# RWKV loop: low-rank widening products as three single passes on row halves into two banks; delta loop with its transposed copies made by TensorE again

## The chip, the cores and the metric

The kernel runs on one core of one Trainium2 chip. The metric is the device time of one execution in microseconds (us); a change of the median by more than 0.3% (17 us) is what a measurement of this kernel can tell from no change. PE is TensorE, DVE VectorE, ACT ScalarE, POOL GpSimd, SP the queue that issues most DMAs.

## The reference

One step of a four-layer diffusion backbone, width 1024, on 512 latent and 128 context tokens (640 columns in all, kept with features on partitions). Layers 0 and 3 mix tokens with a bidirectional RWKV-7 scan, layer 1 with attention, layer 2 with a bidirectional gated DeltaNet; each is followed by an MLP and layer norms. What the change touches:

```python
# RWKV mixer, per direction e
lw    = tanh(xw @ w1[e])                      # (tokens, 64): "low" decay part
decay = f(w0[e] + lw @ w2[e])                 # widened to 1024 channels
la    = xa @ a1[e]                            # (tokens, 64)
a     = sigmoid(a0[e] + la @ a2[e])           # widened
g     = sigmoid(xg @ g1) @ g2                 # rank 128, widened, no direction
# DeltaNet, per head, direction and chunk of 64 tokens
tmat  = inverse(eye + low)                    # unit lower triangular 64 x 64
```

The three widening products (`@ w2`, `@ a2`, `@ g2`) are the low-rank products. In both mixers the triangular inverse of each chunk is found by five doubling levels of small products.

## The kernel before

Everything is written by hand: each engine runs its own fixed program, in order, and the engines wait for each other on semaphores. The RWKV loop is `rwkv_heads` (run for layers 0 and 3), the delta loop `delta_heads` (layer 2).

**The RWKV loop.** It works on 8 pairs of heads (128 channels each). Each pair has 5 slots of chunks, each slot 5 levels, so a pair takes 25 steps, numbered q0 to q24; the level is q modulo 5. While slot t is inverted, slot t-1 runs the state chain and slot t+1 is prepared; in the same 25 steps the prologue of the next pair (rates, keys, gates) and the epilogue of the last pair are done in pieces. At one level PE does `times_inverse` (8 matmuls, L1695), DVE masks the result (L2025), PE does `next_inverse` (L1706), DVE transposes what it left (L2042) and ACT copies the untransposed form (L1617); the next level's L1695 needs the transposed form, L1706 the copied form. Behind L1706 in PE's order stand, at levels 1 and 2, 24 token matmuls (L1683), at level 0 products (L1669), and last the prologue or epilogue piece of that step.

All prologue and epilogue pieces go through one PSUM bank, `m_bank`, in turn: PE waits until the piece before is taken out (`m_free`), writes, and raises `m_ps`; ACT or DVE takes it out. The low-rank products are ten pieces per pair: rate at q1 to q4 and in-context rate (`icl`) at q7, q8, q10, q11 (one direction e, which sits on one half of the 128 rows, and one half h of 320 columns each; L1812, taken out by ACT with a tanh, L1565 and L1570), gate at q22 and q23 (128 rows, 320 columns; L1826, L1593). Each is one f32 matmul; the trace has two records for an f32 matmul. Elsewhere the kernel splits f32 operands into an upper and a lower part of type F32R and sums three single passes (upper x upper, upper x lower, lower x upper), as in the large projections (L377).

The first pair's prologue runs ahead of all inverses, when PE has little else.

**The delta loop.** It has 4 pairs of heads of 25 steps with the same levels. `times_inverse` is L3099, the mask L3469, `next_inverse` L3110, the DVE transposes L3486 (levels 0 to 3) and L3483 (the first form, once a slot), the ACT copy L3007. DVE and ACT run the next pair's convolution, normalisation and masks between these; PE has head products (L3060, L3069, L3086, L3126, L3141, L3157, L3166, L3173) and pieces such as sums (L3182), which share `p_bank`. L3086 waits until ACT has scaled the values out of that bank (L3036).

Of the kernel before, what the change touches and what calls it, by code (L numbers as in the profile page):

```python
# [27 lines left out]
P = 128  # L28
# [1323 lines left out]
def rwkv_heads(nc, g, j, low, first_slab, MODS):  # L1352

    turn, mod_turn = pieces_before(MODS)
    names = ["in_loaded:2", "rk_loaded", "v_turned", "cols_loaded", "coefs", "squared", "k_guess", "k_root", "rate_plus", "scanned",
# [7 lines left out]
    with buffers(nc) as (sb, banks), phase(nc, *names) as s:  # L1363
        rk, vv = sb("r_k", 2, T), sb("v_both", 2, 2, T)
        hw, s0, sout = sb("head_w", 2, 3 * P), sb("s0", 2, 2 * C), sb("sout", 2, 2 * C)
# [21 lines left out]
        prod_bank, (y_bank, xt_bank, c_bank, o_bank, m_bank) = (lambda b: (b[0:2], b[2:7]))(banks(7))  # L1387
# [7 lines left out]
        halves = (slice(0, HALF), slice(HALF, T))  # L1395
        blocks_at = (slice(0, 3 * P), slice(3 * P, T))
# [18 lines left out]
        with nc.Block() as block:  # L1415
# [55 lines left out]
            def _(pool):  # L1471
# [23 lines left out]
                def prologue(i, q):  # L1495
                    p = i % 2
                    if q == 1:
                        pool.wait_ge(s["k_guess"], 2 * i + 2)
                        root(nkr, nk, newton_k, wide, s["k_root"], i)
                    for e, when in enumerate((3, 5)):  # L1500
                        if q == when:
                            pool.wait_ge(s["m_free"], turn[i - 1, Q_RATE[2 * e + 1]] + 1)
                            nc.gpsimd.tensor_scalar(ld[:, e, :], ld[:, e, :], 1.0, None, ALU.add).then_inc(s["rate_plus"], 1)
# [42 lines left out]
            def _(act):  # L1546
# [4 lines left out]
                def prologue(i, c, q):  # L1551
# [6 lines left out]
                    for e in range(2):  # L1558
                        for h in range(2):
                            if q == Q_RATE[2 * e + h]:  # L1560
                                act.wait_ge(s["m_ps"], turn[c, q] + 1)
                                if i >= 1:
                                    act.wait_ge(s["scanned"], 2 * i)
                                out = both_ways(ld[:, e, :])[e][:, halves[h]]
                                nc.scalar.activation(out, m_bank[:, 0:HALF], ACT.Tanh, bias=half[:, i, e:e + 1],  # L1565
                                                     scale=0.5).then_inc(s["m_free"], 1)
                            if q == Q_ICL[2 * e + h]:
                                act.wait_ge(s["m_ps"], turn[c, q] + 1)
                                out = both_ways(bk[:, p, 0, e, :])[e][:, halves[h]]
                                nc.scalar.activation(out, m_bank[:, 0:HALF], ACT.Tanh, bias=half[:, i, 2 + e:3 + e],  # L1570
                                                     scale=0.5).then_inc(s["m_free"], 1)
                    for e, (when_in, when_inv, when_key) in enumerate(((6, 7, 9), (8, 9, 12))):
# [11 lines left out]
                        if q == when_key:  # L1584
                            act.wait_ge(s["m_free"], turn[c, Q_ICL[2 * e + 1]] + 1)
                            nc.scalar.activation(bk[:, p, 1, e, :], bk[:, p, 0, e, :], ACT.Identity, bias=ka2[:, i, 1:2],
                                                 scale=ka2[:, i, 0:1]).then_inc(s["key_gain"], 1)
                    for h in range(2):
                        if q == Q_GATE[h]:
                            act.wait_ge(s["m_ps"], turn[c, q] + 1)  # L1590
                            if i >= 2:
                                act.wait_ge(s["y_done"], i - 1)
                            nc.scalar.copy(gate[:, p, halves[h]], m_bank[:, 0:HALF]).then_inc(s["m_free"], 1)  # L1593
# [15 lines left out]

                act.wait_ge(s["cols_loaded"], 32)  # L1610
# [38 lines left out]
            def _(pe):  # L1649
# [149 lines left out]
                def prologue(i, c, q):  # L1799
# [6 lines left out]
                    for m, when in enumerate((Q_RATE, Q_ICL)):  # L1806
                        for e in range(2):
                            for h in range(2):
                                if q == when[2 * e + h]:
                                    er = rows[e]  # L1810
                                    pe.wait_ge(s["m_free"], turn[c, q])
                                    nc.tensor.matmul(m_bank[:, 0:HALF], hw[er, p, m * P:(m + 1) * P], low[er, m, halves[h]],  # L1812
                                                     start=True, stop=True).then_inc(s["m_ps"], 1)
                    for h in range(2):
# [9 lines left out]
                        if q == Q_GATE[h]:  # L1824
                            pe.wait_ge(s["m_free"], turn[c, q])
                            nc.tensor.matmul(m_bank[:, 0:HALF], hw[:, p, 2 * P:3 * P], low[:, 2, halves[h]], start=True,  # L1826
                                             stop=True).then_inc(s["m_ps"], 1)
# [71 lines left out]
            def _(dve):  # L1899
                dve.wait_ge(s["cols_loaded"], 32)  # L1900
# [802 lines left out]
def delta_heads(nc, g):  # L2703
# [6 lines left out]
             "lt_raw", "lt_ready", "x0t_ready", "x0_copied", "y_ps", "y_ready", "xt_ps", "x_copied", "xt_copied",  # L2710
             "chain_y", "tmp_out", "chain_v", "v_new", "chain_s", "s_ready", "o_ps", "o_out",
             "o_sum", "o_squares", "y_guess", "y_root", "z_tanh", "z_ready", "y_half", "y_done", "p_ps", "p_free"]
    with buffers(nc) as (sb, banks), phase(nc, *names) as s:
# [20 lines left out]
        p_bank, y_bank, xt_bank, c_bank, o_bank, *h_bank = banks(7)  # L2734
# [36 lines left out]
        with nc.Block() as block:  # L2771
# [174 lines left out]
            def _(act):  # L2946
# [100 lines left out]
            def _(pe):  # L3047
# [41 lines left out]

                def times_inverse(t, level):  # L3090
# [12 lines left out]
                def next_inverse(t, level):  # L3103
# [3 lines left out]
                    x = x_in(level)  # L3107
                    for u in range(4):
# [111 lines left out]
                for t, level, c, q in positions():  # L3220
# [22 lines left out]
                    if level == 4:  # L3243
                        if chains(t):
# [15 lines left out]
            def _(dve):  # L3260
# [204 lines left out]
                for t, level, c, q in positions():  # L3465
# [15 lines left out]
                    if level == LEVELS - 1 and prepares(t):  # L3481
# [218 lines left out]
```

## Time and profile before

| | |
|---|---|
| median of three runs | 5779.91 us (5773.89 to 5789.08) |
| profiled execution, time | 5780.33 us |
| its span, first to last instruction | 5778.4 us |
| mean granted TensorE clock (share of 2.4 GHz) | 0.927 |
| busy: PE, DVE, ACT, POOL | 5059.4, 2608.5, 1664.2, 586.4 us |
| RWKV loops | about 449 to 1168 us and 4426 to 5145 us of the span |
| delta loop | about 3050 to 3560 us |

A row of the timeline gives start, duration, engine, line, operation, output <- input, shape and the number of merged instructions; in brackets the engine's idle time before it and what ended it. PEld is the weight load that belongs to a matmul.

### The profile page before, as it was taken

To read this page: it belongs to the slowest core of one execution; us is meant where nothing else is said; L and a number is where in the kernel's file an instruction comes from. 1 tells how busy PE (TensorE), PEld (TensorE's weight loads), DVE (VectorE), ACT (ScalarE), POOL (GpSimd) and SP (SyncE) were. 2 spreads that over 40 slices of the span, in tenths; PEclk is the share of its full clock that TensorE was granted. 3 is DMA by queue.
4 is the path that set the end of the run, shared out by engine and by line. 5 is a ranking of instruction groups with operands and counts; after the bars stand their busy time and mean duration, and the time that the engine had idled before them with its cause. 6 is when DMAs were issued, how large, how long until landed. Compare 5 with 4: busy or idle time off the path is not lost. (4 is left out here: it accounts for less than half of the span.)

```text
span 5778.4 us, 132403 instructions
## 1 busy us (share of the span) xinstructions
PE 5059.4 (88%) x58464; PEld 4554.8 (79%) x58464; DVE 2608.5 (45%) x4834; ACT 1664.2 (29%) x3367; POOL 586.4 (10%) x1105
## 2 busy tenths in 40 slices
PE   6897999969997888998977887899878999978997
PEld 2686887869997678997876676899767788778997
DVE  0514666634333464333325644433362666644333
ACT  1222323232223453222322222322232332323222
POOL 0002333200000000000002221000001333310000
PEclk8997999989998899999988877999988999989998
DMA  9571000012211201220321111122022000011221
GB/s 379 204 280 50 15 25 26 6 60 88 73 66 44 52 31 56 77 73 30 123 94 48 42 36 63 59 73 80 30 100 74 17 22 25 15 57 59 73 76 44
DMA packets 99209, 410.86 MB, mean 71 GB/s; under 512 B 18091, under 2 KB 33835, under 8 KB 68974
## 3 DMA queue, kind: packets, MB, share of 16 engines
q1 hardware_dynamic: 87158, 376.71, 18.9%
q10 hardware_dynamic: 11520, 26.22, 1.2%
q8 instruction: 437, 7.16, 0.5%
q14 instruction: 94, 0.77, 0.0%
HBM read 358.20 MB, written 39.44 MB: 69 GB/s over the span
## 5 line engine op out<-in xcount | busy, mean ns | idle before, releaser
L377 PE MATMUL bank<-src_hi,ring_hi 128*128 128x320 f32 x4032 | 937.2, 314 | 156.7 <-DVE ring_lo L358 59.8
L377 PE MATMUL bank<-src_lo,ring_hi 128*128 128x320 f32 x4032 | 928.2, 312 | 0.0
L377 PE MATMUL bank<-src_hi,ring_lo 128*128 128x320 f32 x4032 | 926.9, 311 | 0.0
L377 PEld LDWEIGHTS bank<-src_hi,ring_hi 128*128 128x128 f32 x4032 | 681.3, 191 | 184.0 <-issue 174.0
L377 PEld LDWEIGHTS bank<-src_lo,ring_hi 128*128 128x128 f32 x4032 | 683.8, 190 | 0.0
L377 PEld LDWEIGHTS bank<-src_hi,ring_lo 128*128 128x128 f32 x4032 | 682.7, 190 | 0.0
L718 ACT ACTIVATE stage<-bank 128x320 f32<-128x320 f32 x512 | 196.1, 435 | 1444.9 <-PE bank L377 1444.9
L369 DVE TENSOR_TENSOR ring_lo<-ring,ring_hi 128x2048 fp32r<-128x2048 f32 x178 | 407.6, 2290 | 408.5 <-ACT ring_hi L365 407.6
L377 PE MATMUL bank<-hidden_hi,ring_hi 128*128 128x320 f32 x2048 | 473.4, 313 | 0.0
L377 PE MATMUL bank<-hidden_lo,ring_hi 128*128 128x320 f32 x2048 | 471.2, 312 | 0.0
L377 PE MATMUL bank<-hidden_hi,ring_lo 128*128 128x320 f32 x2048 | 470.5, 311 | 0.0
L762 DVE TENSOR_TENSOR delta<-delta,stage 128x640 f32<-128x640 f32 x128 | 105.7, 826 | 664.4 <-ACT stage L718 664.4
L377 PEld LDWEIGHTS bank<-hidden_lo,ring_hi 128*128 128x128 f32 x2048 | 346.8, 190 | 0.0
L377 PEld LDWEIGHTS bank<-hidden_hi,ring_lo 128*128 128x128 f32 x2048 | 346.5, 190 | 0.0
L377 PEld LDWEIGHTS bank<-hidden_hi,ring_hi 128*128 128x128 f32 x2048 | 346.5, 190 | 0.0
L365 ACT CAST ring_hi<-ring 128x2048 fp32r<-128x2048 f32 x178 | 339.6, 1908 | 14.5 <-ACT stage L2563 4.5
L1617 ACT COPY h<-bank 128x256 f32<-128x256 f32 x320 | 119.3, 373 | 760.1 <-DVE h L2042 760.1
L1695 PEld LDWEIGHTS bank<-h 64*64 64x64 f32 x6400 | 220.6, 136 | 135.7 <-DVE h L2042 77.4
L1706 PE MATMUL bank<-h,y 64*64 64x64 f32 x6400 | 270.7, 224 | 57.0 <-DVE y L2025 52.1
L757 DVE TENSOR_TENSOR stage<-stage 128x640 f32<-128x640 f32 x128 | 105.7, 826 | 457.1 <-ACT stage L718 457.1
L1695 PE MATMUL bank<-h 64*64 64x64 f32 x6400 | 273.8, 225 | 27.3 <-DVE h L2042 27.2
L1706 PEld LDWEIGHTS bank<-h,y 64*64 64x64 f32 x6400 | 222.2, 136 | 85.7 <-DVE y L2025 85.4
(402 smaller groups left out, 7784.4 us busy)
## 6 DMA issues: line engine op xcount, KB each, us to landing
ring<-w_mlp SPq DMA_DIRECT2D x128, 1024.0 KB, 4.9
mod_ring<-w_mod SPq DMA_DIRECT2D x48, 2048.0 KB, 9.6
ring<-rw_wrkv SPq DMA_DIRECT2D x22, 1024.0 KB, 6.4
rkv<-stage ACTq DMA_DIRECT2D x48, 320.0 KB, 2.2
ring<-dn_win SPq DMA_DIRECT2D x15, 1024.0 KB, 5.1
r_k<-rkv SPq DMA_DIRECT2D x32, 320.0 KB, 3.5
dn_proj<-stage ACTq DMA_DIRECT2D x32, 320.0 KB, 2.2
src<-mixed SPq DMA_DIRECT2D x24, 320.0 KB, 7.4
```

The lines of the kernel that those rows point to most:

```text
L365: self.nc.scalar.copy(self.hi[:, n % 2], self.raw[:, n % 2]).then_inc(self.s["wh_ready"], 1)
L369: self.nc.vector.tensor_tensor(self.lo[:, n % 2], self.raw[:, n % 2], self.hi[:, n % 2].bitcast(F32), ALU.subtract).then_inc(self.s["wl_re ...
L377: last = self.nc.tensor.matmul(acc[h][:, 0:HALF], wt[:, n % 2, k, m * P:(m + 1) * P], x[:, k, h * HALF:(h + 1) * HALF], start=first and q ...
L718: last = nc.scalar.activation(stage[:, u % 2, h * HALF:(h + 1) * HALF], acc[u % DEEP][h][:, 0:HALF], ACT.Relu if u < NB else ACT.Copy)
L757: link(nc.vector.tensor_tensor(row, row, row, ALU.mult))
L762: nc.vector.tensor_tensor(delta[:, u - NB, :], delta[:, u - NB, :], row, ALU.add).then_inc(s["added"], 1)
L1617: nc.scalar.copy(flat(xx[:, level % 2, 1, :, :]), four(xt_bank)).then_inc(s["xt_copied"], 1)
L1695: last = nc.tensor.matmul(y_bank[hr, u * C:(u + 1) * C], lt[hr, t % 2, u, :], x[hr, 0, u, :], start=True, stop=True)
L1706: last = nc.tensor.matmul(xt_bank[hr, u * C:(u + 1) * C], y[hr, u, :], x[hr, 1, u, :], start=True, stop=True)
```

## The change

The pieces q of the prologue become fewer: rate at q1 and q2, `icl` at q7 and q8, gate at q22. A piece of rate or `icl` now holds both directions of one column half: six F32R matmuls, three for each direction, the directions in turn, direction 0 into `m_bank` and direction 1 into a new bank `m_bank2`; ACT takes out two tanh results before it raises `m_free` once. The gate piece holds both column halves, one in each bank, six matmuls on 128 rows. The split parts are new buffers: `low` is split once per call (upper copy on ACT, difference on DVE, 3 x 640 columns each, before their other work), the weights of each pair on POOL at q0 (copy and difference, 384 columns each). DVE, ACT and POOL waits that named the old pieces name the new ones.

In the delta loop the DVE transposes L3486 and L3483 go. PE makes the transposed form as a second product (`x_bank`, 8 matmuls at levels 0 to 3 ahead of the old eight), ACT copies it and then the other; the first form is transposed by 8 matmuls with the identity (`first_inverse`, at level 4) and copied by ACT.

```diff
-Q_KSUM, Q_RATE, Q_KNORM, Q_ICL = 0, (1, 2, 3, 4), (5, 6), (7, 8, 10, 11)
+Q_KSUM, Q_RATE, Q_KNORM, Q_ICL = 0, (1, 2), (5, 6), (7, 8)
-Q_BONUS, Q_GATE = (18, 19), (22, 23)
+Q_BONUS, Q_GATE = (18, 19), (22,)
 # rwkv_heads, POOL
+                    if q == 0:
+                        pool.wait_ge(s["in_loaded"][p], 48 * (i // 2 + 1))
+                        if i >= 2:
+                            pool.wait_ge(s["m_ps"], turn[i - 3, Q_GATE[0]] + 1)
+                        nc.gpsimd.tensor_copy(hw_hi[:, p, :], hw[:, p, :]).then_inc(s["hw_upper"], 1)
+                        pool.wait_ge(s["hw_upper"], i + 1)
+                        nc.gpsimd.tensor_tensor(hw_lo[:, p, :], hw[:, p, :], hw_hi[:, p, :].bitcast(F32),
+                                                ALU.subtract).then_inc(s["hw_lower"], 1)
 # ACT
+                        if q == Q_ICL[h]:
+                            act.wait_ge(s["m_ps"], turn[c, q] + 1)
+                            for e in range(2):
+                                out = both_ways(bk[:, p, 0, e, :])[e][:, halves[h]]
+                                last = nc.scalar.activation(out, two_banks[e][:, 0:HALF], ACT.Tanh, bias=half[:, i, 2 + e:3 + e], scale=0.5)
+                            last.then_inc(s["m_free"], 1)
...
+                nc.scalar.copy(low_hi[:, :, :], low[:, :, :]).then_inc(s["low_upper"], 1)
                 act.wait_ge(s["cols_loaded"], 32)
 # PE
-                                    nc.tensor.matmul(m_bank[:, 0:HALF], hw[er, p, m * P:(m + 1) * P], low[er, m, halves[h]],
-                                                     start=True, stop=True).then_inc(s["m_ps"], 1)
+                                if m == 0 and h == 0:
+                                    pe.wait_ge(s["low_lower"], 1)
+                                    pe.wait_ge(s["hw_lower"], i + 1)
+                                for n, (wt, x) in enumerate(((hw_hi, low_hi), (hw_hi, low_lo), (hw_lo, low_hi))):
+                                    for e, er in enumerate(rows):
+                                        last = nc.tensor.matmul(two_banks[e][:, 0:HALF], wt[er, p, m * P:(m + 1) * P], x[er, m, halves[h]],
+                                                                start=(n == 0), stop=(n == 2))
+                                last.then_inc(s["m_ps"], 1)
...
+                    if q == Q_GATE[0]:
+                        pe.wait_ge(s["m_free"], turn[c, q])
+                        for n, (wt, x) in enumerate(((hw_hi, low_hi), (hw_hi, low_lo), (hw_lo, low_hi))):
+                            for h in range(2):
+                                last = nc.tensor.matmul(two_banks[h][:, 0:HALF], wt[:, p, 2 * P:3 * P], x[:, 2, halves[h]],
+                                                        start=(n == 0), stop=(n == 2))
+                        last.then_inc(s["m_ps"], 1)
 # delta_heads, ACT
+                    if level == LEVELS - 1 and prepares(t):
+                        act.wait_ge(s["x0_ps"], t + 2)
+                        nc.scalar.copy(flat(x0[:, 0, :, :]), four(x_bank)).then_inc(s["x0_copied"], 1)
                     if inverts(t):
                         if level < LEVELS - 1:
-                            act.wait_ge(s["x_copied"], (LEVELS - 1) * t + level + 1)
+                            act.wait_ge(s["x_ps"], (LEVELS - 1) * t + level + 1)
+                            nc.scalar.copy(flat(xx[:, level % 2, 0, :, :]), four(x_bank)).then_inc(s["x_copied"], 1)
+                            act.wait_ge(s["xt_ps"], LEVELS * t + level + 1)
                             nc.scalar.copy(flat(xx[:, level % 2, 1, :, :]), four(xt_bank)).then_inc(s["xt_copied"], 1)
 # PE
+                def first_inverse(n):
+                    pe.wait_ge(s["x0t_ready"], n + 1)
+                    for u in range(4):
+                        for hr in rows:
+                            last = nc.tensor.matmul(x_bank[hr, u * C:(u + 1) * C], x0[hr, 1, u, :], i64[hr, :], start=True, stop=True)
+                    last.then_inc(s["x0_ps"], 1)
...
+                    if level < LEVELS - 1:
+                        for u in range(4):
+                            for hr in rows:
+                                last = nc.tensor.matmul(x_bank[hr, u * C:(u + 1) * C], x[hr, 1, u, :], y[hr, u, :],
+                                                        start=True, stop=True)
+                        last.then_inc(s["x_ps"], 1)
 # DVE
-                    if level == LEVELS - 1 and prepares(t):
-                        dve.wait_ge(s["x0t_ready"], t + 2)
-                        nc.vector.transpose(flat(x0[:, 0, :, :]), flat(x0[:, 1, :, :])).then_inc(s["x0_copied"], 1)
-                    if level < LEVELS - 1 and inverts(t):
-                        dve.wait_ge(s["xt_ps"], LEVELS * t + level + 1)
-                        nc.vector.transpose(flat(xx[:, level % 2, 0, :, :]), four(xt_bank)).then_inc(s["x_copied"], 1)
```

## Rows read from the trace of the kernel before

**Rows 1.** Windows: first RWKV loop, delta loop, a projection; busy PE, PEld, DVE, ACT, POOL; PEclk.

```profile
569.00:1160.00 591.00, 550.99 (x13218) 477.48 (x13218) 385.08 (x909) 175.43 (x464) 177.29 (x300) 1.00 0.06 18
...
3050.00:3550.00 500.00, 407.00 (x6048) 349.68 (x6048) 269.17 (x658) 135.88 (x416) 120.04 (x268) 0.84 0.14 35
1450.00:1500.00 50.00, 50.00 (x343) 50.00 (x342) 18.00 (x19) 10.74 (x17) 0.00 (x0) 1.00 0.25 85
```

**Rows 2.** Timeline, RWKV loop, one pair's q1 (a level with token matmuls).

```profile
762.78 0.25 POOL L1486 TENSOR_SCALAR newton_k<-nk 128x10 f32<-128x10 f32 x1 [12.92 <-DVE nkr L1946]
...
763.83 0.45 DVE L2042 STREAM_TRANSPOSE h<-bank 128x256 f32<-128x256 f32 x1
...
764.42 0.80 PE L1812 MATMUL bank<-low,head_w 64*128 64x320 f32 x2
...
765.15 0.68 PE L1695 MATMUL bank<-h 64*64 64x64 f32 x16
...
765.66 0.40 PE L1767 MATMUL bank<-tok 64*64 64x64 f32 x8
```

**Rows 3.** Timeline, the same pair's q3 (level 3, no token matmuls).

```profile
769.21 1.83 POOL L1503 TENSOR_SCALAR ld<-ld 128x640 f32<-128x640 f32 x1 [0.26 <-ACT ld L1565]
...
770.22 0.80 PE L1812 MATMUL bank<-low,head_w 64*128 64x320 f32 x2
770.34 0.45 DVE L2042 STREAM_TRANSPOSE h<-bank 128x256 f32<-128x256 f32 x1 [0.45 <-PE bank L1706]
770.83 0.37 ACT L1617 COPY h<-bank 128x256 f32<-128x256 f32 x1 [1.70 <-DVE h L2042]
...
770.96 0.68 PE L1695 MATMUL bank<-h 64*64 64x64 f32 x16
771.10 0.53 ACT L1565 ACTIVATE ld<-bank,half 128x320 f32<-128x320 f32 x1
```

**Rows 4.** Timeline, the same pair's q4 and q11.

```profile
772.58 1.45 DVE L1960 TENSOR_TENSOR_SCAN gc<-const,ld 128x640 f32<-128x640 f32 x1
...
773.48 0.80 PE L1812 MATMUL bank<-low,head_w 64*128 64x320 f32 x2
...
797.18 1.12 DVE L1973 TENSOR_TENSOR bt_kt<-bt_kt,r_k 128x640 f32<-128x640 f32 x1
...
797.39 0.80 PE L1812 MATMUL bank<-low,head_w 64*128 64x320 f32 x2
```

**Rows 5.** Timeline of PE, attention: two f32 products on row halves, two banks.

```profile
2064.59 1.13 PE L2228 MATMUL scores<-kt,qkv 64*128 64x512 f32 x4
2065.55 0.39 PE L2231 MATMUL scores<-kt,qkv 64*128 64x128 f32 x4
2065.87 0.49 PE L2244 MATMUL probs_t<-diag,probs 128*128 128x128 f32 x2
```

**Rows 6.** Timeline, start of the first RWKV loop, ACT and PE.

```profile
455.28 0.83 ACT L1549 ACTIVATE sq<-r_k,hcols 128x640 f32<-128x640 f32 x1 [8.65 <-DMA r_k<-rkv]
...
459.53 1.43 PE L1812 MATMUL bank<-low,head_w 64*128 64x320 f32 x2 [0.36 <-ACT nk L1557]
461.57 1.43 PE L1812 MATMUL bank<-low,head_w 64*128 64x320 f32 x2 [0.62 <-ACT ld L1565]
```

**Rows 7.** Waits in the delta loop: who for whom, us, times, longest.

```profile
PE bank L3099 <- DVE xx L3486: 41.0, 65, 1.6
...
ACT xx L3007 <- DVE xx L3486: 317.3, 80, 14.7
```

**Rows 8.** Timeline, delta loop, one pair's q2 and q3.

```profile
3182.09 0.68 PE L3110 MATMUL bank<-xx,y 64*64 64x64 f32 x16
...
3182.89 0.45 DVE L3486 STREAM_TRANSPOSE xx<-bank 128x256 f32<-128x256 f32 x1 [0.20 <-PE bank L3110]
...
3183.40 0.68 PE L3099 MATMUL bank<-xx,lt 64*64 64x64 f32 x16 [0.62 <-DVE xx L3486]
...
3186.23 0.68 PE L3110 MATMUL bank<-xx,y 64*64 64x64 f32 x16 [1.56 <-DVE y L3469]
```

More of the change, by code:

```diff
@@ L1364, in rwkv_heads @@
         rk, vv = sb("r_k", 2, T), sb("v_both", 2, 2, T)
+        low_hi, low_lo = (sb(n, 3, T, dt=F32R) for n in ("low_hi", "low_lo"))
+        hw_hi, hw_lo = (sb(n, 2, 3 * P, dt=F32R) for n in ("head_w_hi", "head_w_lo"))
         hw, s0, sout = sb("head_w", 2, 3 * P), sb("s0", 2, 2 * C), sb("sout", 2, 2 * C)
@@ L1584, in prologue @@
                         if q == when_key:
-                            act.wait_ge(s["m_free"], turn[c, Q_ICL[2 * e + 1]] + 1)
+                            act.wait_ge(s["m_free"], turn[c, Q_ICL[1]] + 1)
                             nc.scalar.activation(bk[:, p, 1, e, :], bk[:, p, 0, e, :], ACT.Identity, bias=ka2[:, i, 1:2],
                                                  scale=ka2[:, i, 0:1]).then_inc(s["key_gain"], 1)
[L1588 to L1593, printed above, removed]
+                    if q == Q_GATE[0]:
+                        act.wait_ge(s["m_ps"], turn[c, q] + 1)
+                        if i >= 2:
+                            act.wait_ge(s["y_done"], i - 1)
+                        for h in range(2):
+                            last = nc.scalar.copy(gate[:, p, halves[h]], two_banks[h][:, 0:HALF])
+                        last.then_inc(s["m_free"], 1)
                 def epilogue(i, c, q):
@@ L1806, in prologue @@
                     for m, when in enumerate((Q_RATE, Q_ICL)):
[L1807 to L1811, printed above, removed]
-                                    nc.tensor.matmul(m_bank[:, 0:HALF], hw[er, p, m * P:(m + 1) * P], low[er, m, halves[h]],
-                                                     start=True, stop=True).then_inc(s["m_ps"], 1)
+                        for h in range(2):
+                            if q == when[h]:
+                                pe.wait_ge(s["m_free"], turn[c, q])
[7 more added lines that the diff above has]
+                                last.then_inc(s["m_ps"], 1)
                     for h in range(2):
@@ L1823, in prologue @@
                                              stop=True).then_inc(s["m_ps"], 1)
[L1824 to L1827, printed above, removed]
+                    if q == Q_GATE[0]:
+                        pe.wait_ge(s["m_free"], turn[c, q])
+                        for n, (wt, x) in enumerate(((hw_hi, low_hi), (hw_hi, low_lo), (hw_lo, low_hi))):
+                            for h in range(2):
+                                last = nc.tensor.matmul(two_banks[h][:, 0:HALF], wt[:, p, 2 * P:3 * P], x[:, 2, halves[h]],
+                                                        start=(n == 0), stop=(n == 2))
+                        last.then_inc(s["m_ps"], 1)
                 def epilogue(i, c, q):
@@ L1899, in _ @@
             def _(dve):
+                dve.wait_ge(s["low_upper"], 1)
+                nc.vector.tensor_tensor(low_lo[:, :, :], low[:, :, :], low_hi[:, :, :].bitcast(F32), ALU.subtract).then_inc(s["low_lower"], 1)
                 dve.wait_ge(s["cols_loaded"], 32)
@@ L2733, in delta_heads @@
         vtok = spare[:, 2560:3584].rearrange("p (r u c) -> p r u c", r=2, u=4)
-        p_bank, y_bank, xt_bank, c_bank, o_bank, *h_bank = banks(7)
+        p_bank, y_bank, x_bank, xt_bank, c_bank, o_bank, *h_bank = banks(8)
         rows = [slice(0, C), slice(C, P)]
@@ L3243, in _ @@
                     if level == 4:
+                        if prepares(t):
+                            first_inverse(t + 1)
                         if chains(t):
```

28 lines of the change are left out of this document (12 added, 16 removed).

## The prediction

> **What bounds the kernel now.** I read the page's windows first, for the stages. A projection fills PE without a break; one window of it shows 343 matmuls in 50 us, so a single pass of 320 columns costs 0.146 us there [rows 1]. The first RWKV loop has PE busy 551 of 591 us at granted clock 1.00, DVE 385, ACT 175, POOL 177; the delta loop has PE busy 407 of 500 us, at a mean granted clock of 0.84 [rows 1]. So in the RWKV loop PE's own instructions are nearly the whole time, and in the delta loop PE waits for others in a fifth of it. The chain of waits from the last instruction back ends in the closing norm and says nothing of these loops, so I went to the timeline, step by step.
>
> In the RWKV loop each step is a ring: products, mask, products, transpose, next step. What a low-rank product costs depends on what stands beside it. At q1, 24 token matmuls follow the second inverse product; the transpose ends at 763.83 + 0.45 = 764.28, before the low-rank product starts at 764.42, and the next inverse product follows it at 765.15 [rows 2]. The 0.73 us between lie on the path in full. At q3 nothing else follows: the product at 770.22 runs beside the transpose, which ends at 770.79, and the next inverse product starts at 770.96 [rows 3]. In the delta loop PE starts 0.06 us after a transpose's end (3182.89 + 0.45 = 3183.34 to 3183.40) [rows 8]; with that, q3 could have gone on at 770.85, and the product costs 0.11.
>
> **RWKV loop, what goes.** I price one pair's 25 steps; seven pairs of each of the two loops are prepared inside the loop, so 14 of them.
> - q4: the product at 773.48 goes. DVE's scan, which the next mask stands behind, ends at 772.58 + 1.45 = 774.03; the mask is wanted about 0.73 after its product's start, at 774.21. All 0.73 is saved [rows 4].
> - q11: the product at 797.39 goes, but DVE multiplies until 798.30, where the mask would be wanted at 797.39 + 0.73 = 798.12. 0.18 of 0.73 stays: 0.55 saved [rows 4]. q10 has a product of the same form behind a level's other matmuls and a DVE multiply too: 0.55 again.
> - q3 and q23 (both level 3): 0.11 each, 0.22 [rows 3].
>
> **What stays, in three passes.** The question is whether the two row halves run at once. The attention shows f32 products of just this form, two row halves into two banks: the pair with 512 columns takes 2065.55 - 2064.59 = 0.96 us, that with 128 columns 0.32 [rows 5]. The slope is 0.64 / 384 = 1.67 ns a column for both, while the single product of 320 columns at q1 takes 0.73. Two together thus cost about what one does. Three passes instead of an f32 product's four (my reading of 0.146 us against 1.67 x 320 = 0.53) give 0.40 us; the rest of the 0.73, 0.20, is the fixed cost of starting and leaving the group, and stays. That makes 0.60. If weight loads set the pace (four in 0.32 us, 0.08 each [rows 5], six here) it is 0.48 + 0.20 = 0.68. I take 0.64 between: q1, q2 and q7 save 0.09 each, 0.27 together, and q8, beside a transpose, 0.09. If the halves do not overlap it is 6 x 0.146 + 0.20 = 1.08, a loss of 0.35 at each of the four.
> - Gate at q22: six passes on all rows, nothing to overlap, 0.88 + 0.20 = 1.08 for 0.73: 0.35 lost.
>
> Sum of a pair: 0.73 + 0.55 + 0.55 + 0.22 + 0.27 + 0.09 - 0.35 = 2.06 us; times 14, 28.8. Without overlap: 0.73 + 1.10 + 0.22 - 5 x 0.35 = 0.30, times 14, 4. With 0.60 a piece: about 31.
>
> **What is added beside.** ACT takes two tanh of 0.53 each at q1, q2, q7, q8. It sat idle 1.70 us before its copy at q3 [rows 3], so one more tanh fits: nothing; if that slack were gone, 4 x 0.53 x 14 = 30 us. POOL's two split instructions at q0 have 384 columns; 640 columns take it 1.83 [rows 3], so about 2.2 for both, in the 12.92 us that POOL waits before the root at q1 [rows 2]: nothing; without that cover the root would be late, and the key norm at q5 behind it. The split of `low` takes ACT and DVE one pass of 1920 columns each at the loop's start; by 1.45 us for DVE's 640 [rows 4] at most 4.4 us on DVE, and ACT waits 8.65 us there for a load [rows 6]. The first product starts at 459.53, ten us after the loop's first instructions: nothing, at worst 4 us a loop.
>
> The first pair's prologue has products one by one, 2.04 us from one to the next (459.53 to 461.57), PE at its lower clock level [rows 6]. Four pieces of 2.04 become two of about 2.4 (1.07 for three passes at that level, 0.4 fixed, two tanh): 3.4 saved for rates, as much for `icl`. But DVE's serial work follows, and starts when the first direction's key is there, only slightly earlier. I take 1.5 us a loop, 3 in all (0 to 6).
>
> **Delta loop, what goes back.** PE gets 80 second products and 20 identity products, each like an inverse product: 765.66 - 765.15 = 0.51 us [rows 2]. DVE loses 100 transposes of 0.45, ACT gains 100 copies of 0.37 (L1617 [rows 3]).
> - At levels 0 to 2 PE now stands still while DVE transposes: 41.0 us in 65 waits, 0.63 each [rows 7]. The old product, now second, fills that gap, and the copy that the next level needs takes 0.37 instead of 0.45. I give 12 such steps a pair: 12 x 0.08 = 1.0 gained.
> - At level 3 other pieces (sums, spreads) follow at four of five steps, and the added product is on the path: 4 x 0.51 = 2.0 lost.
> - The identity product at level 4 is on the path where PE is gapless, in about three of five slots: 1.5 lost.
> - DVE no longer queues a transpose ahead of its convolution work. At q3 PE waits 1.56 us for a mask that stands behind that work [rows 8]; 0.45 of it goes. I count some four such steps a pair, up to 0.7 where masks also delayed the transpose: 2.0 gained.
>
> A pair is 0.5 slower, four pairs 2 us. The ends: all 100 products on the path, 51 us lost; or PE's waits for transposes gone and nothing exposed, 41 us gained. Of the clock I take nothing: the delta loop's mean is 0.84, lower after sparse stretches, and more work in the gaps could hold it higher, or the same work at the lower level could cost twice.
>
> **Sum** against the profiled execution's 5780.33 us (its span 5778.4, and the three runs' median 5779.91, are the same within 0.04%): -28.8 - 3 + 2 = -29.8, so 5750.5 us, say 5750.
>
> **Rivals.**
> 1. *The row halves do not overlap for single passes.* Against it stand the f32 pairs [rows 5]; for it, that no F32R pair on row halves is in the trace. -4 - 3 + 2 = -5: 5775, no change that can be told.
> 2. *The delta loop warms up.* With its gaps filled, PE keeps the full clock in stretches that now run at half. At 0.84 a third of the 500 us is at the lower level; if a quarter of that time is won back, 0.25 x 160 = 40, by chance the same as all transposes' waits gone: 5710. For it: the gaps of 0.63 us [rows 7]; against: sparse work such as sums stays.
> 3. *ACT's queue becomes the delta loop's ring.* The handoff that starts each next level moves from DVE to ACT, behind ACT's scalings, tanh and squares. It decides when the 80 handoffs come 0.6 us late on average: 48 us, against some 31 gained elsewhere, 5797, slower than before. Against it: ACT sat idle 317.3 us ahead of its 80 copies, 4.0 each [rows 7]. The Trainium skill, TensorEngine Tiling (Array Packing), section PSUM Bottleneck, warns that packing matmuls speeds up TensorE but not the emptying of PSUM, which may become the bottleneck; by that rule the time would go the way of this rival, 5797, and the idle time just quoted is why I do not follow it.
> 4. *The delta loop loses a part*, half of its added work exposed: +25 instead of +2, 5773, no change.
>
> **Chances.** Forecast (5735 to 5762) 0.58; rival 2 0.12; rival 1 0.13; rival 4 0.09; rival 3 0.08. Faster by over 0.3% (below 5763; 17 us is about what a measurement of this kernel tells from no change): 0.70; within it 0.22; slower 0.08. The range leaves out rival 3 and the far half of rival 2: 5712 to 5782.
>
> **What would show it.** After the change, groups of six F32R products at q1 and q2 that start 0.6 to 0.7 us before the next inverse product: right; about 1.1: rival 1. At q4 and q11 the next inverse product follows the level's other matmuls at once, and 25 steps take some 2 us less. In the delta loop the wait of `times_inverse` for a handoff should nearly vanish, now ended by ACT; if it stays at 0.6 or grows, rival 3. A delta loop shorter by tens of us with a granted clock near 0.95 is rival 2. The prediction is wrong if the RWKV loops shorten by much less than 15 us each, or if the delta loop moves by more than 20.

## The result, and the profile after

The changed kernel takes 5691.70 us in the median of four runs (5688.65 to 5694.39), beside 5783.33 us (5773.89 to 5789.08, four runs) of the kernel before: ratio 0.9843, 95% interval 0.9826 to 0.9860. It is 91.6 us faster, where 29.8 were forecast, and lies 20 us under the range. Its profiled execution spans 5691.5 us.

Line numbers after the change: the RWKV mask is L2048, `times_inverse` L1709, `next_inverse` L1720, the low-rank products L1829, the gate L1846; in the delta loop the mask is L3512, `times_inverse` L3134, the second product L3146, the old one L3151, the identity product L3122, the ACT copies L3033 and L3035.

The stages first. Windows of the kernel before, from the first to the last matmul of the first RWKV loop, the delta loop and the second RWKV loop (columns as in [rows 1]):

```profile
456.90:1192.20 735.30, 660.14 (x15007) 562.70 (x15008) 455.67 (x1045) 211.90 (x544) 219.59 (x368) 0.95 0.06 18
3019.50:3587.10 567.60, 437.93 (x6208) 377.12 (x6208) 291.77 (x709) 147.79 (x437) 137.01 (x320) 0.80 0.15 39
4434.50:5162.60 728.10, 652.92 (x15007) 557.58 (x15008) 455.36 (x1045) 211.96 (x544) 219.57 (x368) 0.96 0.06 18
```

The same three stretches after:

```profile
465.60:1172.20 706.60, 619.93 (x15088) 554.82 (x15088) 451.93 (x1045) 208.17 (x544) 231.30 (x384) 0.96 0.06 19
3003.50:3523.30 519.80, 433.89 (x7808) 381.44 (x7808) 252.25 (x609) 183.55 (x537) 139.81 (x320) 0.90 0.16 43
4372.50:5076.60 704.10, 617.42 (x15087) 552.15 (x15088) 451.89 (x1045) 208.10 (x544) 231.27 (x384) 0.97 0.06 19
```

The loops lost 28.7, 47.8 and 24.0 us, 100.5 in all; the span lost 86.9. The other 13.6 lie in code that is the same: 8.7 ahead of the first loop, 4.5 in the attention; both stretches differ as much between executions of unchanged code. In the delta loop TensorE's granted clock rose from 0.80 to 0.90, over stretches that hold the first pair's sparse prologue too.

Timeline of after, q1 of a pair, to be held against [rows 2]:

```profile
754.24 0.45 DVE L2065 STREAM_TRANSPOSE h<-bank 128x256 f32<-128x256 f32 x1
...
754.82 0.41 PE L1829 MATMUL bank<-low_hi,head_w_hi 64*128 64x320 f32 x2
...
755.07 0.31 PE L1829 MATMUL bank<-low_lo,head_w_hi 64*128 64x320 f32 x2
...
755.21 0.31 PE L1829 MATMUL bank<-low_hi,head_w_lo 64*128 64x320 f32 x2
...
755.45 0.68 PE L1709 MATMUL bank<-h 64*64 64x64 f32 x16
755.57 0.94 ACT L1576 ACTIVATE ld<-bank,half 128x320 f32<-128x320 f32 x2
```

Each of the three rows of L1829 holds two matmuls, one of each direction, started together. The group takes 0.63 us to the next inverse product (754.82 to 755.45), in place of 0.73.

Timeline of after, q3 to q4, against [rows 3, 4]:

```profile
677.92 0.45 DVE L2065 STREAM_TRANSPOSE h<-bank 128x256 f32<-128x256 f32 x1 [0.45 <-PE bank L1720]
...
678.42 0.68 PE L1709 MATMUL bank<-h 64*64 64x64 f32 x16 [0.55 <-DVE h L2065]
...
679.15 0.42 DVE L2048 TENSOR_TENSOR y<-bank,table 128x256 f32<-128x256 f32 x1 [0.78 <-PE bank L1709]
...
680.05 1.45 DVE L1983 TENSOR_TENSOR_SCAN gc<-const,ld 128x640 f32<-128x640 f32 x1
...
680.61 0.40 PE L1795 MATMUL bank<-h,sa 64*64 64x64 f32 x8
...
680.84 0.63 PE L1709 MATMUL bank<-h 64*64 64x64 f32 x16
...
681.52 0.42 DVE L2048 TENSOR_TENSOR y<-bank,table 128x256 f32<-128x256 f32 x1
```

At q3 no product stands beside the transpose, and the next inverse product starts 0.05 us after its end. At q4 the inverse product follows the level's other matmuls at once, and the next mask comes 2.37 us after the last one (679.15 to 681.52).

Timeline of after, the gate at q22: six passes over all rows, 1.07 us to the next inverse product.

```profile
741.44 0.56 PE L1846 MATMUL bank<-low_hi,head_w_hi 128*128 128x320 f32 x2
...
741.84 0.45 PE L1846 MATMUL bank<-low_lo,head_w_hi 128*128 128x320 f32 x2
...
742.13 0.45 PE L1846 MATMUL bank<-low_hi,head_w_lo 128*128 128x320 f32 x2
...
742.51 0.68 PE L1709 MATMUL bank<-h 64*64 64x64 f32 x16
```

Waits in the delta loop after, who for whom, against [rows 7]:

```profile
PE bank L3114 <- ACT h L3064: 25.9, 18, 1.7
...
PE bank L3134 <- ACT xx L3033: 0.2, 1, 0.2
```

`times_inverse` waits 0.2 us once for a handoff, where it waited 41.0 us in 65 times. What is left is the wait of the next slot's products for the shared bank: 25.9 us in 18.

Timeline of after, delta loop, q23 (level 3), against [rows 8]:

```profile
3256.56 0.68 PE L3146 MATMUL bank<-y,xx 64*64 64x64 f32 x16
...
3257.08 0.63 PE L3151 MATMUL bank<-xx,y 64*64 64x64 f32 x16
3257.29 0.37 ACT L3033 COPY xx<-bank 128x256 f32<-128x256 f32 x1 [0.54 <-PE bank L3146]
...
3257.64 0.94 PE L3229 MATMUL bank<-const,h 128*128 128x128 f32 x6
...
3258.51 0.68 PE L3134 MATMUL bank<-xx,lt 64*64 64x64 f32 x16
```

The second product L3146 now stands ahead of the old one, ACT copies its result at 3257.29, and PE does not pause before the next L3134.

### The profile page after: what moved, and what is told of

It reads as the page before. It is cut to its first block and busy times, and to the rows that moved or that the text cites. A ratio compares the mean times of both kernels' runs of the same rounds, so it can differ in the third digit from the quotient of the medians.

```text
span 5691.5 us, 135947 instructions
## 1 busy us (share of the span) xinstructions
PE 4989.6 (88%) x60224; PEld 4551.8 (80%) x60224; DVE 2566.1 (45%) x4736; ACT 1696.2 (30%) x3469; POOL 612.8 (11%) x1137
## 5 line engine op out<-in xcount | busy, mean ns | idle before, releaser
L1720 PE MATMUL bank<-h,y 64*64 64x64 f32 x6400 | 267.3, 222 | 57.5 <-DVE y L2048 52.6
L1709 PE MATMUL bank<-h 64*64 64x64 f32 x6400 | 270.6, 224 | 43.1 <-DVE h L2065 42.7
L1709 PEld LDWEIGHTS bank<-h 64*64 64x64 f32 x6400 | 218.4, 134 | 107.9 <-DVE h L2065 78.4
L1720 PEld LDWEIGHTS bank<-h,y 64*64 64x64 f32 x6400 | 219.5, 134 | 88.1 <-DVE y L2048 85.7
```

Source lines behind the costliest of these rows:

```text
L1709: last = nc.tensor.matmul(y_bank[hr, u * C:(u + 1) * C], lt[hr, t % 2, u, :], x[hr, 0, u, :], start=True, stop=True)
L1720: last = nc.tensor.matmul(xt_bank[hr, u * C:(u + 1) * C], y[hr, u, :], x[hr, 1, u, :], start=True, stop=True)
```

## The experiments

To compare delta loops I use the stretch from their first to their last mask, and the time at the lower clock level (1.2 GHz): a mean granted clock of 0.84 over 490.0 us says that 2 x 0.16 of it, 157 us, ran there. The clock is given to two places, so such a time is good to about 5 us. A loop's time is that of one profiled execution, a kernel's time the median of its runs.

**The two parts alone.** `lowrank_only` is the kernel after with `delta_heads` of before, `delta_only` the kernel before with `delta_heads` of after.

> The kernel after with the delta loop of before. If the two parts are independent, the RWKV loops alone give what their stretches lost between the two traces, 28.8 and 24.0 us, 53 in all: 5730. The forecast's own sum for this part, 31.8 us, would be 5748. If the delta loop also profits from what runs ahead of it, less than 48 us stay for the delta part.

> The kernel before with the delta loop of after. Independent parts: 48 us faster, 5735, with a granted clock near 0.95 in the delta loop. The forecast's sum for this part was 2 us slower.

Measured: `lowrank_only` 5729.93 us beside 5785.38, ratio 0.9916 (0.9890 to 0.9943); `delta_only` 5728.89, ratio 0.9910 (0.9884 to 0.9937). Both parts gain about half, and the product of the ratios, 0.9827, is the whole within its interval. The delta windows of `before`, `lowrank_only`, `after` and `delta_only`, one fence each:

```profile
3055.80:3545.80 490.00, 400.07 (x5958) 343.74 (x5960) 264.77 (x649) 134.81 (x411) 117.92 (x264) 0.84 0.14 36
```

```profile
3027.50:3512.40 484.90, 395.29 (x5958) 339.43 (x5960) 264.79 (x649) 134.97 (x411) 117.97 (x264) 0.85 0.14 36
```

```profile
3041.00:3484.60 443.60, 397.48 (x7542) 349.24 (x7544) 225.62 (x550) 170.30 (x510) 120.63 (x264) 0.96 0.16 40
```

```profile
3056.10:3494.30 438.20, 392.74 (x7540) 344.05 (x7542) 225.43 (x549) 170.36 (x510) 120.46 (x264) 0.97 0.16 40
```

The old delta loop takes 490.0 and 484.9 us at a clock of 0.84 and 0.85, the new one 443.6 and 438.2 at 0.96 and 0.97: the time at the lower level falls from 157 and 145 us to 35 and 26. The forecast of +2 us for this part is refuted.

**Filling TensorE's pauses, or freeing DVE's queue.** Two theories. *Clock*: the added products fill the pauses, TensorE keeps its clock, and the clock is the gain. *Handoff*: the transposes left DVE's queue, and the ring of steps is shorter at any clock. The first pair of runs adds the products without the handoff, and the handoff without the products.

```diff
 # delta_filler: before, with these into a spare bank; nobody reads it
+                    if level < LEVELS - 1:
+                        for u in range(4):
+                            for hr in rows:
+                                nc.tensor.matmul(x_bank[hr, u * C:(u + 1) * C], x[hr, 1, u, :], y[hr, u, :], start=True, stop=True)
                     for u in range(4):
                         for hr in rows:
                             last = nc.tensor.matmul(xt_bank...
 # and first_inverse(t + 1) at level 4, likewise unread
 # delta_no_products: before, ACT in DVE's place (the first form likewise)
-                        nc.vector.transpose(flat(xx[:, level % 2, 0, :, :]), four(xt_bank)).then_inc(s["x_copied"], 1)
+                            nc.scalar.copy(flat(xx[:, level % 2, 0, :, :]), four(xt_bank)).then_inc(s["x_copied"], 1)
```

> The kernel before with the 80 second products and 20 identity products added into a spare bank that nobody reads; DVE's transposes stay on the path. Theory fill (the added products keep TensorE's clock up, and the clock is the gain): at least half of the 48 us is gained, 5735 to 5759, and the delta loop's granted clock rises from 0.84 to above 0.92. Theory handoff (the transposes left DVE's queue, and that shortens the ring of steps at any clock): no gain, 0 to 25 us slower, since only work is added.

> The kernel before with the delta loop's DVE transposes gone and nothing in their place on TensorE: ACT copies the untransposed form to both places (the transposition is left out). Theory handoff: nearly the whole 48 us or more, 5720 to 5745. Theory fill: little, 5765 to 5783, with a granted clock of at most 0.87 in the delta loop.

Measured: `delta_filler` 5794.85 us, ratio 1.0021 (1.0003 to 1.0039); `delta_no_products` 5749.34, ratio 0.9943 (0.9926 to 0.9960). Windows of the two delta loops:

```profile
3055.20:3569.40 514.20, 427.86 (x7542) 377.16 (x7544) 265.31 (x649) 134.82 (x411) 117.37 (x264) 0.89 0.14 34
```

```profile
3055.50:3518.30 462.80, 387.65 (x5958) 331.80 (x5960) 224.73 (x550) 161.88 (x510) 119.25 (x264) 0.87 0.15 38
```

Neither does it alone. The loops take 514.2 and 462.8 us, with 113 and 120 us at the lower level. But `delta_filler` was badly built: the unread products stand ahead of the old ones, so DVE's transposes come 0.51 us later, by estimate 80 times, 41 us, and the pauses stay. PE's wait for the transposes there:

```profile
PE bank L3105 <- DVE xx L3498: 39.1, 65, 1.2
```

That is as much as in `before`, 41.0 us in 65 waits [rows 7]. The next pair puts the products behind.

```diff
 # filler_behind (before) and no_products_filled (delta_no_products): the same 80 products
                     last.then_inc(s["xt_ps"], 1)
+                    if level < LEVELS - 1:
+                        for u in range(4):
+                            for hr in rows:
+                                nc.tensor.matmul(x_bank[hr, u * C:(u + 1) * C], x[hr, 1, u, :], y[hr, u, :],
+                                                 start=True, stop=True)
```

> The kernel before with the 80 second products of the delta loop issued behind the old product, into a spare bank that nobody reads (no identity products); DVE's transposes stay. In the filler run before this one they stood ahead of the old product and so made every transpose 0.5 us late. Theory clock: work that only fills TensorE's pauses brings the granted clock up; the delta loop falls from 490 us to 470 or less and its time at the lower clock from 155 us to under 90; the whole 5745 to 5765. Theory handoff: the loop stays within 10 us of 490 or grows, since nothing leaves the ring.

> The run without products (ACT copies the untransposed form twice, the transposition left out) plus the 80 products that nobody reads, behind the product that is copied. Theory clock: added work makes the loop shorter, from 463 us to 430 to 445, with under 40 us at the lower clock; the whole 5715 to 5735. Theory handoff: the same 463 us or up to 25 more, the whole 5745 to 5775.

Measured: `filler_behind` 5750.53 us beside 5788.16, ratio 0.9944 (0.9927 to 0.9961); `no_products_filled` 5739.93, ratio 0.9922 (0.9907 to 0.9936). Windows of the delta loops:

```profile
3054.20:3512.80 458.60, 400.20 (x7238) 348.66 (x7240) 264.79 (x649) 134.93 (x411) 118.32 (x264) 0.93 0.15 39
```

```profile
3052.10:3500.50 448.40, 404.00 (x7236) 351.42 (x7238) 224.91 (x549) 162.19 (x510) 119.61 (x264) 0.92 0.16 39
```

PE's wait for the transposes in `filler_behind`:

```profile
PE bank L3099 <- DVE xx L3491: 7.9, 21, 1.2
```

Work that nobody reads makes the loop of before 31 us shorter (490.0 to 458.6), with every DVE transpose still there, and takes 93 us from the lower level (157 to 64). At full clock these products shorten nothing: the 18 steps of a middle pair for which `before` and `lowrank_only` show a time at full clock (mask to mask; more on them below) sum to 80.0 us there and to 81.0 in `filler_behind`. So the clock is shown as a cause by itself. On top of the freed queue the products bring 14 us (462.8 to 448.4), less than the 18 to 33 expected, and 72 us stay low; the two kernels' ratios overlap at their ends, so the size of this step is not sure. Handoff alone is 27 us with 37 us less at the lower level; at half speed that is up to 18 of the 27, so it works partly through the clock too. With the pauses filled in both, the freed queue brings 10 us (458.6 to 448.4).

That the lower level costs time is read from one step of one code: q1 of the third pair in `before`, q1 of the second pair in `lowrank_only`, whose delta code is the same, and q1 of the third pair in `filler_behind`, which has more to do:

```profile
3302.30:3310.91 8.61, 7.50 (x88) 6.63 (x90) 4.18 (x9) 3.05 (x7) 4.36 (x6) 0.56 0.33 84
```

```profile
3146.76:3153.35 6.59, 5.47 (x104) 4.79 (x104) 4.45 (x9) 3.05 (x7) 3.32 (x4) 1.00 0.01 2
```

```profile
3295.50:3302.10 6.60, 5.95 (x120) 5.26 (x120) 4.46 (x10) 3.05 (x7) 3.33 (x4) 1.00 0.45 112
```

8.61 us at 0.56, 6.59 and 6.60 at 1.00. The DMA traffic differs (84, 2 and 112 GB/s, the last column) but does not set the time. The Trainium skill, TensorE: Matmul & The Clock Gate, section A second HAM failure mode: psum-queue depth-cycling, tells of a kernel whose short idle times between groups of matmuls made the clock swing, so that the throughput fell though single matmuls did not. These runs agree: in `before` PE waited 0.63 us at a time for transposes [rows 7], and filling just that gap took 93 us from the lower level.

**The identity products.** `first_form_dve` is the kernel after with the first form transposed by DVE again.

```diff
 # PE, level 4; ACT's wait and copy of this product go too
-                        if prepares(t):
-                            first_inverse(t + 1)
...
 # DVE, level 4
+                        nc.vector.transpose(flat(x0[:, 0, :, :]), flat(x0[:, 1, :, :])).then_inc(s["x0_copied"], 1)
```

> The kernel after with the first form transposed by DVE again (the 20 identity products and their ACT copies gone), the 80 second products kept. By the forecast's term for the identity product (1.5 us a pair on the path, 6 us in all) the delta loop falls from about 443 to 437 us. Rival: these 20 groups stand in sparse places and help to hold TensorE's clock: without them the loop grows by 5 us or more, with over 45 us at the lower clock.

Measured: 5700.84 us, ratio 0.9859 (0.9842 to 0.9877); the window of its delta loop:

```profile
3042.30:3491.70 449.40, 400.12 (x7236) 347.40 (x7238) 231.23 (x569) 163.17 (x491) 119.38 (x264) 0.93 0.16 39
```

449.4 us, 63 of them at the lower level. Five executions of the loop of after, unchanged, took 438.2 to 446.9, so this one, a single execution, lies 2.5 us above the longest: the rival has the direction. Of the level-4 steps that ran at full clock in both kernels (middle pairs, mask to mask) the identity product makes q4 0.17 and q24 0.15 us longer and q19 no longer, where the forecast charged 0.51 at three of five.

**Do the row halves overlap by their order?** `rows_serial` swaps the two loops of L1829.

```diff
-                                for n, (wt, x) in enumerate(((hw_hi, low_hi), (hw_hi, low_lo), (hw_lo, low_hi))):
-                                    for e, er in enumerate(rows):
+                                for e, er in enumerate(rows):
+                                    for n, (wt, x) in enumerate(((hw_hi, low_hi), (hw_hi, low_lo), (hw_lo, low_hi))):
```

> The kernel after with the six passes of a low-rank piece in another order: three of direction 0, then three of direction 1, in place of the directions in turn. If row halves run at once only when neighbours in the order lie on different rows, each of four pieces costs 0.3 to 0.4 us more, a pair 1.2 to 1.6, 14 pairs 17 to 22 us: 5709 to 5714, and the step from q1 to q2 takes 3.45 to 3.55 in place of 3.15. If there is no overlap at all, nothing changes: 5692.

Measured: 5690.38 us, ratio 0.9835 (0.9819 to 0.9850), a pair of 82.7 us as in after. Timeline of PE at q1:

```profile
752.88 0.42 PE L1829 MATMUL bank<-low_hi,head_w_hi 64*128 64x320 f32 x2
753.13 0.33 PE L1829 MATMUL bank<-low_lo,head_w_hi 64*128 64x320 f32 x2
753.27 0.33 PE L1829 MATMUL bank<-low_hi,head_w_lo 64*128 64x320 f32 x2
753.53 0.27 PE L1709 MATMUL bank<-h 64*64 64x64 f32 x2
```

My expectation fell. The program now issues three passes of one direction and then three of the other, yet the records are those of after: the first passes of both directions together, 0.25 us later the second ones. The halves overlap in this order too.

**Merging or splitting?** `lowrank_f32` keeps the merged pieces, with one f32 product for each direction, the gate as before, and no splits.

```diff
-                                for n, (wt, x) in enumerate(((hw_hi, low_hi), (hw_hi, low_lo), (hw_lo, low_hi))):
-                                    for e, er in enumerate(rows):
-                                        last = nc.tensor.matmul(two_banks[e][:, 0:HALF], wt[er, p, m * P:(m + 1) * P], x[er, m, halves[h]],
-                                                                start=(n == 0), stop=(n == 2))
+                                for e, er in enumerate(rows):
+                                    last = nc.tensor.matmul(two_banks[e][:, 0:HALF], hw[er, p, m * P:(m + 1) * P], low[er, m, halves[h]],
+                                                            start=True, stop=True)
...
```

> The kernel after with two f32 products, one per direction, into the two banks in place of the six single passes, the gate as two f32 pieces again, and no split of low or of the head weights. If the merging of two directions into one piece is what pays, a piece costs 0.73 as one f32 product did: against after, 4 x 0.09 more for the pieces and 0.22 less for the gate, 0.14 a pair, 2 us: 5694. If the three passes pay, it is 20 us or more above after: 5712 or more.

Measured: 5694.25 us, ratio 0.9837 (0.9821 to 0.9853): no difference from after. A pair takes 82.8 us. Timeline of PE at q1:

```profile
756.92 0.81 PE L1813 MATMUL bank<-low,head_w 64*128 64x320 f32 x4
757.66 0.33 PE L1697 MATMUL bank<-h 64*64 64x64 f32 x4
```

Two f32 products in 0.74 us, where one took 0.73 [rows 2]. The merging pays; the three passes give 0.1 us at each of four pieces, and the gate takes about 0.2 of it back: 82.8 us a pair against 82.6.

**DVE held up by POOL.** Between before and after q9 fell from 3.63 to 3.13 us, though no product left it. DVE's sum of the outputs and POOL's product meet there. DVE and POOL in `before`, `after`, and `decays_first` (ACT's exponentials ahead of the two tanh, so that POOL starts earlier):

```profile
703.73 1.88 DVE L2003 TENSOR_TENSOR o_sum<-oo 128x640 f32<-128x640 f32 x1
```

```profile
703.48 1.46 POOL L1510 TENSOR_TENSOR at_rt<-r_k,decays 128x640 f32<-128x640 f32 x1 [4.84 <-ACT decays L1579]
```

```profile
695.62 0.78 DVE L2026 TENSOR_TENSOR o_sum<-oo 128x640 f32<-128x640 f32 x1
```

```profile
695.88 1.84 POOL L1521 TENSOR_TENSOR at_rt<-r_k,decays 128x640 f32<-128x640 f32 x1 [5.16 <-ACT decays L1591]
```

```profile
686.72 1.55 DVE L2027 TENSOR_TENSOR o_sum<-oo 128x640 f32<-128x640 f32 x1
```

```profile
686.14 1.45 POOL L1521 TENSOR_TENSOR at_rt<-r_k,decays 128x640 f32<-128x640 f32 x1 [4.33 <-ACT decays L1576]
```

```diff
 # decays_first, ACT: this block moves ahead of the tanh of q8
+                    for e, when_in in enumerate((6, 8)):
+                        if q == when_in:
...
+                            nc.scalar.activation(decay_at(e, 1), chunked(gc[:, e, :]), ACT.Exp,
+                                                 scale=-0.5 * HALF_DECAY).then_inc(s["decay_in"], 1)
```

> The kernel after with ACT's decay exponentials of q6 and q8 ahead of the two tanh of the in-context rate, so that POOL's product at q9 starts about 1 us earlier, before DVE's sum of the outputs instead of after it. Theory: the 0.50 us that q9 lost between before and after is DVE held up by POOL: q9 goes back from 3.13 to about 3.63, a pair to 83.1, the whole 7 us slower. Rival: the product that left q10 freed something at q9: q9 stays at 3.13.

Measured: 5685.72 us (two runs), ratio 0.9845 (0.9818 to 0.9872), not to be told from after; q9 takes 3.31 us, q10 2.97 for 3.08. The engine that starts first runs at its own pace, the other waits: the sum takes 0.78 us when it starts 0.26 ahead of POOL's product, 1.88 and 1.55 when it starts 0.25 and 0.58 behind it, and POOL then takes 1.84 in place of 1.46. In both of the late cases the sum ends 0.67 to 0.68 us after POOL's end (705.61 and 704.94, 688.27 and 687.59), so POOL's start sets q9. The direction is as expected; the size, 0.18 for 0.50, is not, because POOL's head start was longer than in before. The Trainium skill, SBUF — State Buffer, section SBUF: two separate sides, says that DVE with two SBUF inputs and GpSimd lock a port pair for a whole instruction, first come first served. The trace agrees within 0.14 us: had the later one begun only at the other's end and taken 0.78 us (the sum) or 1.46 (the product), the ends would be 705.72, 697.86 and 688.37, and they are 705.61, 697.72 and 688.27.

**A faster kernel.** `products_later` takes up the 25.9 us that PE still waited.

```diff
                     if level == 1:
-                        if prepares(t):
-                            products(t + 1)
                         if chains(t):
                             chain_v(t - 1, 0)
                             outputs_before(t - 1, 0)
+                        if prepares(t):
+                            products(t + 1)
```

> The kernel after with one change in the delta loop: at level 1 the products of the next slot are issued behind the chain's value product and the outputs' first part instead of ahead of them. In after, TensorE stands still 25.9 us in 18 waits there, until ACT has scaled the values out of the shared bank; the two moved groups take about 1.6 us and fit into 1.44 us each. Theory: TensorE's pauses are what the loop still pays for, also by the clock: 18 to 30 us less in the loop, the whole 5660 to 5674, and the wait nearly gone. Rival: the wait only moves on, to the masks or the next inverse product: under 6 us, 5686 or more.

> The kernel of the run with the later products, and the gate as two f32 pieces again. By the steps of after, q22 goes back from 3.59 to 3.26 and q23 from 2.44 to 2.56: 0.21 a pair, a pair of 82.4 us in place of 82.6, 3 us in all; too little for the median, to be read in the steps. If the gate's price lies elsewhere, the steps do not change.

Measured: `products_later` 5661.41 us beside 5775.22, ratio 0.9804 (0.9787 to 0.9822); `best`, which has the gate of before too, 5670.72, ratio 0.9808 (0.9785 to 0.9831). Delta window and PE's wait in `products_later`:

```profile
3028.60:3450.60 422.00, 396.37 (x7540) 348.72 (x7542) 226.31 (x549) 170.29 (x510) 120.68 (x264) 0.95 0.17 42
```

```profile
PE bank L3114 <- ACT h L3064: 4.6, 4, 1.3
```

The wait falls to 4.6 us and the loop to 422.0. The mean clock stays at 0.95, so this gain is the wait itself. In `best` q22 goes from 3.59 to 3.26 us and q23 from 2.44 to 2.55, as expected, a pair to 82.4; the medians of the two do not tell them apart. Both beat before; beside after (0.9826 to 0.9860), `products_later` is below in its whole interval.

## Why the prediction was wrong

**The RWKV pair was right step by step, but for one step.** From mask to mask, forecast and measured savings of a steady pair in us: q4 0.73 and 0.87; q10 0.55 and 0.56; q11 0.55 and 0.62; q3 with q23 0.22 and 0.23; q1, q2 and q7 0.27 and 0.28; q8 0.09 and 0.09; the gate -0.35 and -0.33. Missing is q9, 0.50: I priced ACT's longer tanh as hidden, but behind it stood the exponential that POOL's product waits for, and DVE's sum went first. That this delay came out as a gain was luck. The pair went from 85.48 to 82.65, 2.83 saved for 2.06. Rival 1 fell: the halves overlap in full.

**The first pair** is the second miss of that part. Its prologue up to the first mask gave 2.3 and 2.6 us for the 1.5 taken. Its own 25 steps went from 88.2 to 77.8 and from 82.4 to 76.2 us, where I took the steady pair's saving. Windows of the first loop's first pair, before and after:

```profile
499.00:587.20 88.20, 81.65 (x1746) 69.36 (x1744) 51.66 (x118) 24.87 (x60) 23.06 (x32) 0.86 0.06 17
```

```profile
505.40:583.20 77.80, 69.83 (x1754) 63.34 (x1752) 51.54 (x117) 24.35 (x60) 24.87 (x35) 0.98 0.07 20
```

25 us of it ran at the lower level before, 3 after. Most of the two first pairs' savings is chance: in `delta_only`, with the RWKV code of before, the same pairs took 79.7 and 82.3 us, and the four other traces with that code give 159.5 to 162.1 us for the two together, where this trace of before has 170.6. Some 10 of the 16.6 us are thus the execution and not the change. Both loops together lost 52.7 us in the profile, for 31.8 forecast; without these 10 it would be some 43.

**The delta loop's clock is the step that failed.** "Of the clock I take nothing" is the term: the delta loop was put at +2 us and gave -47.8, and by the sums below, taken for all four pairs, some 40 of these 50 us came with the clock. At full clock the forecast was near: of a middle pair's 25 steps 18 ran wholly at full clock at least once in either version (the traces of before and `lowrank_only` for one, after and `delta_only` for the other); their shortest such times, from mask to mask, sum to 80.0 us with DVE's transposes and 78.9 with the second products. As forecast, level 3 pays (q18 and q23 0.47 more each), DVE's relief gives back (q5 1.39, q7 0.74 less). The other seven steps, q8 to q10 and q13 to q16, never ran at full clock in before; in mean over the middle pairs they took 46.0 us, and 37.4 after. For them the two filler runs give a bound: they keep the transposes of before and only add products. Their shortest times (q8 and q9 in `delta_filler`, the others in `filler_behind`, q14 and q15 not even there at full clock) sum to 37.0 us, the shortest after to 36.0. So at full clock a middle pair takes, by estimate, at most 117.0 us with the transposes and 114.9 with the second products, and it went from 134.7 to 116.8: at most 2.1 of the 17.9 us gained are the shorter path, the rest came with the clock. The path, which I had put at 0.5 us a pair slower, was thus mis-sized by a little, the clock in full.

**Rival 2 was the truth of that part**, with a chance of 0.12: 47.8 us for its 40. Its reason (filled gaps) is shown by `filler_behind`; that the gaps must be filled without delaying the handoff, by `delta_filler`. Its time, 5710, is above the result because the RWKV loops gave 21 us more than my sum in these profiles, half of it by chance, and the delta loop 8 more than the rival's 40. I had the row that speaks for it, 0.84, in the first view that I read, and priced the ring's steps at full clock instead.

**Rival 3 fell**: PE waits 0.2 us for ACT's handoff. The Trainium skill's PSUM Bottleneck (TensorEngine Tiling (Array Packing)) did not bite; ACT had the room that [rows 7] show.

## What to carry to other kernels

Where the granted clock of a stage is well below 1, price a change by what it does to TensorE's pauses as well as to the path: 80 products that nobody read made a loop 31 us shorter, and the same products (with 20 more) in a place where they delayed a handoff made it 24 us longer in the profile (the whole kernel 12 us, by the ratio of its runs). Merge small products that lie on different row halves into one piece with two banks: two cost what one did, and half of the pieces vanish. And before work on an engine is called hidden, look at what it delays on a third engine, and whom that meets.

## What the runs showed of the hardware that was not expected

- Matmuls on different row halves ran side by side in both orders tried: with three passes of one half ahead of three of the other, both halves' first passes still start within one merged record and the second ones 0.25 us later (`rows_serial`). The Trainium skill, TensorE: Matmul & The Clock Gate, section The mechanism, says that matmuls start and end strictly in program order; here the starts did not keep to it, since the first pass of the second half stands fourth in the program and starts ahead of the second pass of the first half.
- POOL's product started 0.51 us later against DVE's sum (0.25 us ahead of it before, 0.26 behind it after), and the step became 0.50 us shorter.
- TensorE's clock fell less when it was given more to do: time at the lower level 157 us, with 80 unread products 64.
